# Memory keys of the cross-attention as seven half-size products per unit, with their sums on GpSimd

## What was changed

The keys from the memory are made by `memory_keys_pe`, with 28 products of 128x128 by 128x128 per unit in two banks of `dve_tiles`, six products a step up to t = 6 and five from there to t = 20. A new function on GpSimd, `memory_sums_pool`, makes three sums of weights per unit and four sums of tokens per layer. ScalarE copies one quarter of the first bank of each unit (t = 3, 8, 13, 19), and VectorE combines the two banks by five additions (t = 5, 10, 16, 21), with the function that the qk and xq units use. The host packs the units in the order of quarters that this form reads. The values from the memory are made as before, after the heads.

```diff
--- before.py
+++ after.py
@@ -114,7 +114,7 @@
 QK_UNITS = 4
 SUMS = {"qk": 0, "out": 12, "xq": 20, "xo": 32, "ffn": 40}
 TOKENS = {"qk": 0, "out": 4, "xq": 8, "xo": 12, "ffn": 16}
-COPIED = {"qk": 0, "out": 4, "xq": 6, "xo": 10, "ffn": 12}
+COPIED = {"qk": 0, "mk": 4, "out": 8, "xq": 10, "xo": 14, "ffn": 16}
 QK_GAINED = {0: 0, 2: 2, 3: 4}
 PAIR_SUMS = {"out": {20: (0, 1), 21: (2,), 22: (3, 4, 5)}, "xo": {4: (0, 1, 2), 6: (3, 4, 5)}}
 BY_BLOCK = [(0, 0), (1, 0), (0, 1), (1, 1)]
@@ -999,6 +999,7 @@
     p.split = {
         "xq": split([p.arena[:, mark + UNIT * i:mark + UNIT * (i + 1)] for i in range(2)],
                     p.arena[:, first_pr:first_pr + UNIT], p.arena[:, mark + 2 * UNIT:mark + 2 * UNIT + 640]),
+        "mk": split([p.spare[:, UNIT * i:UNIT * (i + 1)] for i in range(2)], flat(p.mem), flat(p.mla)[:, 0:640]),
         "qk": split([p.spare[:, UNIT * i:UNIT * (i + 1)] for i in range(2)], flat(p.hrow), p.arena[:, first_pr + UNIT:first_pr + UNIT + 640]),
     }
     assert mark + 2 * UNIT + 640 <= scores
@@ -1023,19 +1024,83 @@
 SCALE = {"gqa": 64 ** -0.5, "diff": 1.0, "swa": 1.0, "mla": 96 ** -0.5, "x": 256 ** -0.5}
 
 
-MEMORY_UNITS = 8
-MEMORY_HEADS = {**{t: 3 for t in range(20)}, 20: 2, 21: 2}
+KEY_UNITS, KEY_MM = 4, 28
+KEY_SUMS = 4 + 3 * KEY_UNITS
+KEY_HEADS = {t: 6 if t < 7 else 5 for t in range(21)}
+KEY_COPIES, KEY_ROWS = (3, 8, 13, 19), (5, 10, 16, 21)
+MEMORY_UNITS = 4
 MEMORY_NORM = 32
 MEMORY_X = {0: 11, 1: 11, 2: 10}
 DIFF_SQUARES, DIFF_ROOTS, DIFF_ROWS = 15, 20, 21
 MLA_COLUMNS, SWA_COLUMNS, DIFF_COLUMNS = 0, 2, 6
 
 
+def memory_keys_pe(p, pe, w, l, n):
+
+    s1, s2, s3, s4 = p.split["mk"].tokens
+    a11, a12, a21, a22 = quarters(p.memgT)
+    for r in range(p.key_mm, p.key_mm + n):
+        j, o = divmod(r, KEY_MM)
+        i, k = divmod(o, KC // 2)
+        tiles = p.dve_tiles
+        if o == 0:
+            p.key_weights, p.key_banks = w.next(), []
+            for _ in range(2):
+                if tiles.opened >= tiles.size:
+                    pe.e.wait_ge(tiles.drained, tiles.opened - tiles.size + 1)
+                p.key_banks.append(shaped(tiles.open(pe), 4, P))
+            p.mark[f"mk{j}"] = tiles.opened
+        if i == 2 and k == 0:
+            pe.e.wait_ge(p.sem("pool_steps"), KEY_SUMS * l + 3 * j + 3 + (4 if j else 0))
+        if j == 0 and i in (3, 5, 6) and k == 0:
+            pe.e.wait_ge(p.sem("pool_steps"), KEY_SUMS * l + 3 + {3: 2, 5: 3, 6: 4}[i])
+        b11, b12, b22, b21 = [shaped(p.key_weights[:, 512 * c:512 * c + 512], KC // 2, P) for c in range(4)]
+        t1, t3, t2, t4 = [shaped(both, KC // 2, P) for both in p.split["mk"].sums[j % 2]]
+        x, y = p.key_banks
+        out, left, right = ((x[:, 0, :], b11, a11), (x[:, 1, :], b21, a12), (y[:, 2, :], t4, a22), (x[:, 2, :], t2, s2),
+                            (y[:, 1, :], t1, s1), (y[:, 0, :], t3, s3), (y[:, 3, :], b22, s4))[i]
+        last = k == KC // 2 - 1
+        ins = (pe.e.matmul if last and i in (3, 6) else w.mm)(out, left[:, k, :], right[:, k, :], start=k == 0, stop=last)
+        if last and i in (3, 6):
+            ins.then_inc(tiles.full, 1)
+        if o == KEY_MM - 1:
+            w.used()
+    p.key_mm += n
+
+
+def memory_sums_pool(p, pool, l):
+
+    p.stream_base = l * (16 * LAYER_UNITS // SLOTS)
+    a11, a12, a21, a22 = quarters(p.memgT)
+    s1, s2, s3, s4 = p.split["mk"].tokens
+    for j in range(KEY_UNITS):
+        v = p.mark["mk_unit"] + j
+        pool.e.wait_ge(p.slot_loaded[v % SLOTS], p.stream_base + 16 * (v // SLOTS + 1))
+        pool.e.wait_ge(p.dve_tiles.full, p.mark[f"mk{j - 2}" if j >= 2 else f"qk{QK_UNITS - 2 + j}"])
+        u = p.slots[v % SLOTS]
+        t1, t3, t2, t4 = p.split["mk"].sums[j % 2]
+        pool.e.tensor_tensor(p.split["mk"].both[j % 2], u[:, 512:1536], u[:, 0:1024], ALU.subtract).then_inc(pool.step(), 1)
+        pool.e.wait_ge(pool.steps, pool.n)
+        pool.e.tensor_tensor(t2, u[:, 1024:1536], t1, ALU.subtract).then_inc(pool.step(), 1)
+        pool.e.wait_ge(pool.steps, pool.n)
+        pool.e.tensor_tensor(t4, u[:, 1536:2048], t2, ALU.subtract).then_inc(pool.step(), 1)
+        if j:
+            continue
+        pool.e.wait_ge(p.act_tiles.drained, p.mark["memory"])
+        pool.e.wait_ge(p.dve_tiles.drained, p.mark["memory_dve"])
+        pool.e.tensor_tensor(s1, a21, a22, ALU.add).then_inc(pool.step(), 1)
+        pool.e.wait_ge(pool.steps, pool.n)
+        pool.e.tensor_tensor(s2, s1, a11, ALU.subtract).then_inc(pool.step(), 1)
+        pool.e.tensor_tensor(s3, a11, a21, ALU.subtract).then_inc(pool.step(), 1)
+        pool.e.wait_ge(pool.steps, pool.n - 1)
+        pool.e.tensor_tensor(s4, a12, s2, ALU.subtract).then_inc(pool.step(), 1)
+
+
 def memory_parts(first, n):
 
     for r in range(first, min(first + n, MEMORY_UNITS * UNIT_MM)):
         u, o = divmod(r, UNIT_MM)
-        if u < 4 or o % 2 == 0:
+        if o % 2 == 0:
             yield u, o
 
 
@@ -1045,26 +1110,19 @@
         tiles = p.dve_tiles
         if o == 0:
             p.memory_weights = w.next()
-            for j in range((1 if u < 4 else NB) if u < 4 or u % 2 == 0 else 0):
+            for j in range(NB if u % 2 == 0 else 0):
                 if tiles.opened >= tiles.size:
                     pe.e.wait_ge(tiles.drained, tiles.opened - tiles.size + 1)
                 p.memory_banks[j] = tiles.open(pe)
-        if u < 4:
-            c, k = divmod(o, KC)
-            last = o == UNIT_MM - 1
-            ins = (pe.e.matmul if last else w.mm)(p.memory_banks[0][:, c * S:(c + 1) * S],
-                                                  p.memory_weights[:, o * P:(o + 1) * P], p.memgT[:, k, :],
-                                                  start=k == 0, stop=k == KC - 1)
-        else:
-            b, k = divmod(o // 2, 4)
-            kk = 4 * (u % 2) + k
-            last = kk == KC - 1
-            ins = (pe.e.matmul if last else w.mm)(p.memory_banks[b], p.memgT[:, kk, b * P:(b + 1) * P],
-                                                  p.memory_weights[:, k * 512:(k + 1) * 512],
-                                                  start=kk == 0, stop=last)
+        b, k = divmod(o // 2, 4)
+        kk = 4 * (u % 2) + k
+        last = kk == KC - 1
+        ins = (pe.e.matmul if last else w.mm)(p.memory_banks[b], p.memgT[:, kk, b * P:(b + 1) * P],
+                                              p.memory_weights[:, k * 512:(k + 1) * 512],
+                                              start=kk == 0, stop=last)
         if last:
             ins.then_inc(tiles.full, 1)
-        if o == (UNIT_MM - 1 if u < 4 else UNIT_MM - 2):
+        if o == UNIT_MM - 2:
             w.used()
     p.memory_mm += n
 
@@ -1072,12 +1130,8 @@
 def memory_fill_dve(p, dve, n):
 
     for u, o in memory_parts(p.memory_seen, n):
-        if u < 4 and o == UNIT_MM - 1:
-            dve.e.wait_ge(p.dve_tiles.full, p.dve_tiles.turn(dve))
-            bank = p.dve_tiles.take(dve)
-            dve.e.tensor_copy(p.xkT[:, 2 * u:2 * u + 2, :], shaped(bank, 2, S)).then_inc(p.dve_tiles.drained, 1)
-        if u >= 4 and u % 2 and (o // 2) % 4 == 3:
-            b, half = o // 8, (u - 4) // 2
+        if u % 2 and (o // 2) % 4 == 3:
+            b, half = o // 8, u // 2
             dve.e.wait_ge(p.dve_tiles.full, p.dve_tiles.turn(dve))
             bank = p.dve_tiles.take(dve)
             dve.e.tensor_copy(p.xv[:, b, half * 512:half * 512 + 512], bank).then_inc(p.dve_tiles.drained, 1)
@@ -1907,13 +1961,14 @@
             mla_turn_pe(p, pe, w)
         if j == 3:
             rows_to_columns_pe(p, pe, w, p.mem_rows, KC, "mem", 1)
-            p.mark["memory"] = p.act_tiles.opened
+            p.mark["memory"], p.mark["memory_dve"] = p.act_tiles.opened, p.dve_tiles.opened
     pe.e.wait_ge(p.act_tiles.drained, p.mark["memory"])
     pe.e.wait_ge(p.dve_tiles.drained, p.dve_tiles.opened)
     p.memory_mm, p.memory_banks = 0, [None] * NB
+    p.key_mm, p.mark["mk_unit"] = 0, w.n
 
     def beside(t):
-        memory_fill_pe(p, pe, w, MEMORY_HEADS.get(t, 0))
+        memory_keys_pe(p, pe, w, l, KEY_HEADS.get(t, 0))
         if t == 2:
             pe.e.wait_ge(p.act_tiles.drained, p.mark["qk"])
         if t == len(HEAD_ITEMS) + 2:
@@ -1996,6 +2051,8 @@
     act.e.activation(p.qk[:, 8, :], bank[:, 0:S], ACT.Copy).then_inc(p.act_tiles.drained, 1)
 
     def beside(t):
+        if t in KEY_COPIES:
+            split_first_act(p, act, "mk", KEY_COPIES.index(t))
         if t == DIFF_ROOTS:
             act.e.wait_ge(p.sem("diff_squares"), 1)
             act.e.activation(p.diff_ss[:, 8:16], p.diff_ss[:, 0:8], ACT.Sqrt, scale=1.0 / 64, bias=p.c("eps")).then_inc(
@@ -2084,7 +2141,8 @@
             dve.e.wait_ge(dve.steps, dve.n)
             dve.e.tensor_tensor(o4, o4, p.diff_ss[:, 16:24].unsqueeze(2).to_broadcast([P, 8, 64]), ALU.mult).then_inc(
                 dve.event("diff_rows"), 1)
-        memory_fill_dve(p, dve, MEMORY_HEADS.get(t, 0))
+        if t in KEY_ROWS:
```

(6 more changed lines are left out.)

## What the kernel has to compute

```python
def cross_attention(h, mem_n, w_q, w_kv, w_o):
    q = (h @ w_q).reshape(B, S, X_HEADS, X_HEAD_DIM)
    k, v = jnp.split(mem_n @ w_kv, 2, axis=-1)      # k: (256 x 1024) @ (1024 x 1024)
    ...
for l in range(DEPTH):                               # DEPTH = 2
    h = rmsnorm(x, g_mix_pre[l])
    ...                                              # three kinds of self-attention on h (20 head items)
    x = x + rmsnorm(mix, g_mix_post[l])
    xo = cross_attention(rmsnorm(x, g_x_pre[l]), rmsnorm(mem, g_x_mem[l]), w_xq[l], w_xkv[l], w_xo[l])
    ...
```

## Where the time went without the edit

| what | before |
|---|---|
| time, median of 3 runs | 1745.63 us |
| the profiled execution: its own time / span | 1746.53 us / 1744.7 us |
| TensorE products (PE) busy | 1563.5 us (90%) |
| VectorE (DVE) busy | 841.3 us (48%) |
| ScalarE (ACT) busy | 377.0 us (22%) |
| GpSimd (POOL) busy | 2.2 us (6 instructions) |
| chain of waits that ended last | PE 73%, DMA 19%, DVE 3%, ACT 2% |
| stage of the heads, first layer | about 72 to 137 us of the span |

### Its profile

How to read it: one execution, slowest core, us unless ns; L and a number is a source line. 1 busy time by engine, 2 the same in 40 slices (tenths; PEclk the granted TensorE clock), 3 DMA queues, 4 the chain that set the end, 5 groups by cost and what they waited for, 6 DMA issues and landing times.

```text
span 1744.7 us, 26463 instructions
## 1 busy us (share of the span) xinstructions
PE 1563.5 (90%) x10938; PEld 1089.4 (62%) x10938; DVE 841.3 (48%) x1699; ACT 377.0 (22%) x952; POOL 2.2 (0%) x6
## 2 busy tenths in 40 slices
PE   9999999999999999999999999999999756656656
PEld 5877878884488786888647778999854212112111
DVE  6676567665577765665646578564522000000001
ACT  4362131110225422311102571111211000000001
POOL 0000000000000000000000000000000000000000
PEclk9999999999999999999999999999999878778777
DMA  9324335344542252543544332221898999999997
GB/s 394 129 74 161 129 118 213 148 190 169 199 175 97 80 187 72 186 188 150 193 175 145 103 114 76 74 75 51 336 390 354 427 425 424 426 423 425 423 421 317
DMA packets 50051, 386.37 MB, mean 221 GB/s; under 512 B 5649, under 2 KB 6161, under 8 KB 10385
## 3 DMA queue, kind: packets, MB, share of 16 engines
q1 hardware_dynamic: 47952, 375.16, 54.5%
q10 hardware_dynamic: 1984, 9.57, 1.4%
HBM read 383.65 MB, written 1.05 MB: 220 GB/s over the span
## 4 chain that ended last, share of the span: by engine, by line
PE 73%; DMA 19%; DVE 3%; ACT 2%; SPq 1%; issue 1%; DVEq 0%; ACTq 0%
PE ps L239 53%; DMA arena<-in_stream 9%; DMA par<-in_stream 7%; PE ps L2383 3%; PE ps L1122 2%; PE ps L1611 2%; DMA const<-in_stream 2%; DMA ring<-in_stream 2%; PE ps L243 1%; PE ps L1221 1%; PE ps L771 1%; PE ps L1254 1%; PE ps L1280 1%; SPq L3817 1%; PE ps L1712 0%
## 5 line engine op out<-in xcount | busy, mean ns | idle before, releaser
L239 PE MATMUL ps<-arena 128*128 128x256 f32 (+4 forms) x2364 | 525.0, 481 | 80.7 <-DMA arena<-in_stream 69.6
L239 PEld LDWEIGHTS ps<-arena 128*128 128x128 f32 (+1 forms) x2364 | 308.9, 172 | 261.1 <-issue 119.4
L239 PE MATMUL ps<-ring,arena 128*128 128x256 f32 (+5 forms) x1172 | 326.2, 517 | 42.4 <-DMA ring<-in_stream 36.0
L239 PEld LDWEIGHTS ps<-ring,arena 128*128 128x128 f32 (+1 forms) x1172 | 178.9, 176 | 163.8 <-issue 80.7
L239 PE MATMUL ps<-arena,ring 128*128 128x256 f32 (+1 forms) x1140 | 235.1, 353 | 0.0
L239 PEld LDWEIGHTS ps<-arena,ring 128*128 128x128 f32 x1140 | 191.0, 191 | 29.2 <-issue 9.9
L3064 DVE TENSOR_TENSOR arena<-arena,ps 128x512 f32<-128x512 f32 x8 | 5.5, 689 | 302.2 <-PE ps L2842 302.2
L2842 PE MATMUL ps<-arena 128*32 128x512 f32 x218 | 133.0, 740 | 0.0
L1169 ACT ACTIVATE arena<-arena,small 128x256 f32<-128x256 f32 x112 | 55.7, 498 | 67.0 <-DVE small L1156 50.6
L239 PE MATMUL ps<-arena,spare 128*128 128x128 f32 x510 | 65.5, 278 | 0.0
L239 PEld LDWEIGHTS ps<-arena,spare 128*128 128x128 f32 x510 | 60.4, 192 | 0.7
(11 more groups left out here) (476 smaller groups left out, 2018.1 us busy)
## 6 DMA issues: line engine op xcount, KB each, us to landing
ring<-in_stream SPq DMA_DIRECT2D x131, 1024.0 KB, 4.9
arena<-in_stream SPq DMA_DIRECT2D x111, 1024.0 KB, 15.5
arena<-in_stream SPq DMA_DIRECT2D x24, 2048.0 KB, 36.6
ring<-in_stream SPq DMA_DIRECT2D x12, 2048.0 KB, 31.8
spare<-in_stream SPq DMA_DIRECT2D x5, 2048.0 KB, 39.4
par<-in_stream SPq DMA_DIRECT2D x8, 1024.0 KB, 38.5
const<-in_stream SPq DMA_DIRECT2D x8, 1024.0 KB, 38.8
spare<-in_stream SPq DMA_DIRECT2D x6, 1024.0 KB, 8.5
```

The lines of the kernel that those rows point to most:

```text
L239: ins = self.pe.e.matmul(out, lhsT, rhs, start=start, stop=stop)
```

## Timing with the edit

The edit cost 1.0% of the run time.

| what | before | after |
|---|---|---|
| time, median (runs) | 1746.18 us (4) | 1764.67 us (4), 1762.47 to 1765.92 |
| ratio, 95% interval | | 1.0103 (1.0089 to 1.0117) |
| span of the profiled execution | 1744.7 us | 1762.0 us |
| VectorE busy | 841.3 us | 867.8 us |
| GpSimd busy | 2.2 us | 51.5 us |

What follows compares the result with a forecast made beforehand. TensorE was taken to bound the heads of both layers: 2.8 us gained by its products, less 0.9 us for VectorE's combinations, gave 1.9 us and a time of 1743.7 us, with a range of 1740.8 to 1749.0 us.

Steps and rivals of the forecast that it cites:

- It stays hidden: Heads, GpSimd's sums: 5 us a unit at half VectorE's pace, against some 14 us from unit to unit, so no cost.
- strongest rival: Heads: GpSimd's sums hold up VectorE's softmax or token sums come late; 13 us lost, 1756 us; all slower outcomes 0.19.
- The gain of the products: Heads, memory keys on TensorE: a unit from 3.46 to 3.12 us, 0.35 us a unit, 2.8 us in both layers.
- VectorE's additions: Heads: five additions, 1.7 us a unit, replace a 0.68 us copy; only the last combination costs, 0.3 to 0.5 us a layer.
- That TensorE sets the time in the heads: Heads of both layers: TensorE's products follow almost without a gap and lead the chain of waits, so products are counted.

## Afterwards

### Why the prediction was wrong

The forecast was 1743.7 us, within 0.2%; the kernel took 1764.67 us, 1.03% longer than before.

**The main cause is GpSimd's sums, through VectorE.** While GpSimd subtracts, VectorE's `tensor_scalar` operations from SBUF to SBUF stand still until GpSimd's instruction ends: one on two numbers per partition lasted 2.00 us instead of 0.17, and the 40 scalings of probabilities in a layer's heads 533 ns instead of 350 in the mean. That is 10.0 us a layer held on an engine that the softmax of every item passes twice, and TensorE waited for the results. The same GpSimd operations beside the otherwise unchanged kernel, on data that nobody uses, gave 1764.58 us, a ratio of 1.0098; the changed kernel with GpSimd's operations cut to 8 columns gave 1749.55 us; with the weight sums cut into pieces of 128 columns, 1751.25 us, though GpSimd was busy longer. ScalarE's exponentials took 498 ns in the mean before and after, so it is VectorE that is held and not every engine. The Trainium skill ("SBUF — State Buffer", Who interferes with whom) states this rule: the pair of ports is an exclusive lock for a whole instruction, `tensor_scalar` can need it, `tensor_reduce` and operations with at most one SBUF input outside the two-port modes do not. The traces agree: a `tensor_reduce` within a 2.35 us GpSimd subtraction took its usual 0.69 us, and so did a copy from PSUM. The same section says that operations with two SBUF inputs contend as well, with a GpSimd operation that reads SBUF. The run with pieces of 128 columns agrees, in one place a layer: a `tensor_tensor` of 128x512 took 0.76 instead of 0.69 us, and the piece beside it 0.90 instead of some 0.5 us.

**"It stays hidden" is the step that failed.** The prediction gave GpSimd's sums a duration and then no cost. I priced GpSimd's sums as work with a deadline, 5 us of it against 14 us from unit to unit. The price was right: 2.35 + 1.27 + 1.27 = 4.9 us a unit. The deadlines were met as well: the second token sum ended at 71.56 + 1.27 = 72.8 us, and TensorE came to it at 77.6 us; the profile shows no wait of TensorE for GpSimd in the heads. But what TensorE never waits for can still stop VectorE, and VectorE was busy 53.6 of the 67.2 us of the heads before, 66.6 of 74.7 after.

**The other side had been named, and was given too little.** The prediction's strongest rival was that GpSimd's sums hold up VectorE's softmax operations; with a quarter of 26 us a layer reaching TensorE it gave 1756 us. The mechanism was right, and it had a chance of 0.19 together with everything else that is slower. Measured, GpSimd worked 24.6 us a layer, VectorE was held for 10.0 us, and the layers became 7.6 and 9.4 us longer (the additions' cost, below, and the products' gain are in these numbers). The waits can cost clock too: behind idle times of 1.15 and 1.67 us in the second layer the granted clock of TensorE stood at 0.50 from 573.65 to 580.40 us, and that layer lost 1.8 us more than the first, with the same instructions. It is no sure cost, since the same idle times in the first layer were followed by a clock of 1.00.

**The gain of the products was read at half its size.** I took 16 records of the timeline for 16 products; a float32 product leaves two. A unit goes from 32 records of 0.216 us, 6.9 us, to 56 of 0.111 us, 6.2 us: 0.69 us and not 0.35 a unit, 5.5 us in both layers. The check was at hand: the code puts three products in a step, and each step's row says x6. The larger gain did not show in the time. With GpSimd cut to 8 columns and the combination replaced by a copy, the kernel took 1745.9 us, a ratio of 1.0000 (0.9990 to 1.0009); its heads were 1.3 us shorter in each layer, not 2.8, mostly because TensorE then lost 0.2 to 0.4 us in each of four places where results of VectorE or ScalarE were not ready as early as it was.

**VectorE's additions were sized right and charged too little.** VectorE adds up the two banks of a unit in 1.68 us (1.7 was forecast). I let only the last combination of a layer cost anything, 0.3 to 0.5 us. With GpSimd's operations cut to 8 columns, the kernel took 1749.55 us with the additions and 1745.9 us with a copy in their place: 3.6 us in both layers (3.0 us by the ratios, between 1 and 5 by their intervals), as TensorE waits 1.43 us for VectorE behind the second unit's combination, where it waits 0.60 us with a copy in its place, and 0.89 us at the end of the heads. With the holds, putting a copy in the place of the additions took 1764.67 - 1758.46 = 6 us away. So even with free sums this change would not have been faster: 1749.55 us is a ratio of 1.0017 (1.0007 to 1.0026).

**That TensorE sets the time in the heads held for the kernel before only.** There VectorE was idle for 13.6 us a layer, in short stretches in which it waits for the next scores. The holds, the additions and TensorE's own shorter steps together ask for 10.0 + 4.0 + 2.8 = 16.8 us of that, which is more than there is; and not all of it can be used, as VectorE still idles 74.7 - 66.6 = 8.1 us after the change.

### What to carry to other kernels

Work put on GpSimd is not free for VectorE: count the VectorE operations beside it of the kinds that are held (here `tensor_scalar` from SBUF to SBUF), take each as held until the end of GpSimd's running instruction, and ask whether VectorE has that room where the work falls. If it must go there, cut it into short instructions: here the held time followed the length of one instruction and not the sum of all. In this kernel that took most of the loss away and still gave no gain (1751.25 us, a ratio of 1.0023). And before a pace is read from a timeline, match its record count with the instruction count of the code.

### What was not expected of the hardware

- Tiny operations are held like large ones: 128x2 elements waited 2.00 us, and 2.34 us in the run with GpSimd's sums beside the kernel before.
- Longer total work in shorter instructions did less harm: 7.0 us a unit in pieces of 128 columns held VectorE 3.3 us a layer, 4.9 us a unit in three instructions 10.0 us.
- GpSimd takes 1.27 us for 128x512 and 2.35 us for 128x1024 in float32, where VectorE takes 0.69 and 1.22 us. The Trainium skill ("GPSIMD Engine Reference", 3.1 Elementwise — side-by-side cycle accounting) measures 4497 against 2293 ns at 2048 elements; the ratio here, 1.8 to 1.9, is close to the 1.96 there. An instruction of 8 columns still takes 201 to 244 ns.
- Idle times of 1 to 3.5 us of TensorE were in several runs followed by a granted clock of 0.50, for some 3 to 7 us, in which a row of scores took up to 2.08 instead of 1.14 us. But the same idle times (1.15, 1.67 and 1.63 us) were also passed at a clock of 1.00, in the changed kernel's first layer.
